# Sending every other weight piece from ScalarE's queue

### Which function is being tuned?

```python
def reference(x, a_w_in, a_sinks, a_w_out, ..., ln_g, ln_b, ffn_w_gate_up, ffn_w_down):
    y = swa_sink_attention(x, a_w_in[0], a_sinks[0], a_w_out[0])
    x = layer_norm(DEEPNORM_ALPHA * x + y, ln_g[0, 0], ln_b[0, 0])
    return layer_norm(DEEPNORM_ALPHA * x + swiglu_ffn(x, ffn_w_gate_up[0], ffn_w_down[0]), ln_g[0, 1], ln_b[0, 1])

def swiglu_ffn(x, w_gate_up, w_down):
    g, u = jnp.split(x @ w_gate_up, 2, axis=-1)
    return (jax.nn.silu(g) * u) @ w_down

def swa_sink_attention(x, w_in, sinks, w_out):
    q, k, v = jnp.split(x @ w_in, [Q_DIM, Q_DIM + KV_DIM], axis=-1)
    ...            # scores in blocks of 128 with ALiBi and a sink per head, softmax, times v
    return o.reshape(B, S, Q_DIM) @ w_out
```

### Which lines change?

The body of SyncE's loop becomes a function, send(engine, i). SyncE calls it for the even pieces, ScalarE for the odd ones; the waits ahead of a piece and its slot are the same. ScalarE's sends stand in its program between its other work: send_until(n) sends all odd pieces i with i - 8 < n that are still to be sent.

```diff
+        def send(engine, i):
+            if i == RAW - 1:
+                engine.wait_ge(w_used, KV_END + 1)
+            if i >= RAW:
+                engine.wait_ge(w_used, i - RAW + 1)
+            if i >= IN_FLIGHT:
+                ahead = i - IN_FLIGHT
+                engine.wait_ge(raw_in[ahead % RAW], 16 * (ahead // RAW + 1))
+            piece = STREAM[i]
+            engine.dma_start(raw[:, i % RAW, 0:piece.cols], source(piece)).then_inc(raw_in[i % RAW], 16)
...
-            for i, piece in enumerate(STREAM):
...
+            for i in range(0, len(STREAM), 2):
+                send(sp, i)
...
+            sent = [1]
+            def send_until(used):
+                while sent[0] < len(STREAM) and sent[0] - IN_FLIGHT < used:
+                    send(act, sent[0])
+                    sent[0] += 2
...
             act.dma_start(ln2_rows, ln2_in).then_inc(ln2_rows_in, 16)
+            send_until(KV_END + 1)
             kv_evac()
+            send_until(KV_END + 2)
             kt_evac()
             for c in range(KVH // 2):
+                send_until(Q_END[c] + 1)
                 q_evac(c)
+                send_until(Q_END[c] + 2)
                 q_cols(c)
-                exps(2 * c)
-                exps(2 * c + 1)
                 for g in (2 * c, 2 * c + 1):
+                    send_until(Q_END[c] + 3 + g % 2)
+                    exps(g)
+                for g in (2 * c, 2 * c + 1):
+                    send_until(Q_END[c] + 5 + 2 * (g % 2))
                     pt_evac(g)
+                    send_until(Q_END[c] + 6 + 2 * (g % 2))
                     o_evac(g)
...
+            send_until(O_END + 1)
             deviation(0)
             for c in range(FF_CHUNKS):
+                send_until(GU_END[c] + 1)
                 gu_evac(c)
+                send_until(GU_END[c] + 2)
                 silu(c)
             load_sqrt()
+            send_until(len(STREAM))
             deviation(1)
```

### What does the profiler show before the change?

One profiled execution on the slowest core, in us unless ns is written; L12 is line 12 of the kernel. 1 busy time (PEld: TensorE's weight loads), 2 busy tenths in 40 slices (PEclk: granted clock), 3 DMA queues, 4 the chain that ended last, 5 costly groups with the idle time before them and its releaser, 6 DMA issues.

```text
span 541.2 us, 3982 instructions; the slowest of 8 cores (538.3 to 541.2 us)
## 1 busy us (share of the span) xinstructions
PE 383.7 (71%) x1648; PEld 122.8 (23%) x1648; DVE 35.4 (7%) x113; ACT 31.9 (6%) x80; POOL 24.7 (5%) x46
## 2 busy tenths in 40 slices
PE   5999989976876776667567666566665766666663
PEld 1443425422221321112111111111111111111110
DVE  2000314104000000000000000000000000000003
ACT  0000313200010000000000000000000000000010
POOL 6830000000000000000000000000000000000000
PEclk9999989997999999999999899999999999999999
DMA  8999999999999999999999999999999999999992
GB/s 240 325 341 343 346 345 340 305 338 342 346 338 348 334 321 342 343 346 346 338 340 335 327 345 344 346 344 342 329 333 346 346 342 346 342 327 332 342 328 100
DMA packets 24937, 178.65 MB, mean 330 GB/s; under 512 B 2772, under 2 KB 2772, under 8 KB 3416
## 3 DMA queue, kind: packets, MB, share of 16 engines
q1 hardware_dynamic: 24912, 178.39, 97.2%
q10 hardware_dynamic: 8, 0.02, 0.0%
HBM read 177.87 MB, written 0.52 MB: 330 GB/s over the span
## 4 chain that ended last, share of the span: by engine, by line
DMA 96%; PE 1%; SPq 1%; DVE 1%; issue 0%; DVEq 0%
DMA raw<-in_w_gu 50%; DMA raw<-in_w_dn 23%; DMA raw<-in_w_out 9%; DMA raw<-in_w_q 9%; DMA raw<-in_w_end 4%; PE ps L566 1%; SPq L252 1%; PE ps L545 0%; DVE y_row L493 0%; DVE y_row L501 0%; DVE stats L441 0%; DVEq L106 0%; SPq L242 0%; PE ps L631 0%; SPq L241 0%
## 5 line engine op out<-in xcount | busy, mean ns | idle before, releaser
L545 PE MATMUL ps<-raw,x1t 128*64 128x512 f32 x704 | 174.6, 619 | 90.3 <-DMA raw<-in_w_gu 89.6
L554 PE MATMUL ps<-raw,hm 128*64 128x512 f32 x320 | 77.5, 604 | 39.7 <-DMA raw<-in_w_dn 39.6
L545 PEld LDWEIGHTS ps<-raw,x1t 128*64 128x64 f32 x704 | 45.1, 139 | 217.7 <-DMA raw<-in_w_gu 143.8
L554 PEld LDWEIGHTS ps<-raw,hm 128*64 128x64 f32 x320 | 20.3, 136 | 90.5 <-DMA raw<-in_w_dn 48.4
L554 PE MATMUL ps<-raw,o_cols 128*64 128x512 f32 x128 | 30.7, 601 | 5.2 <-DMA raw<-in_w_out 5.2
L545 PE MATMUL ps<-raw,head 128*64 128x512 f32 x128 | 31.1, 626 | 0.0
L480 DVE TENSOR_TENSOR hm<-sg,ps 128x256 f32<-128x256 f32 x11 | 4.6, 421 | 376.7 <-ACT sg L356 376.7
L349 ACT ACTIVATE gu_rows<-ps 128x512 f32<-128x512 f32 x11 | 6.6, 597 | 341.6 <-PE ps L545 341.6
L289 POOL TENSOR_SCALAR bias<-head 64x192 f32<-64x192 f32 x32 | 21.9, 684 | 5.6 <-DMA head<-in_head 3.1
L530 PE MATMUL ps<-raw 128*128 128x512 f32 x32 | 17.7, 705 | 2.8 <-DMA raw<-in_w_kv 2.8
L554 PEld LDWEIGHTS ps<-raw,o_cols 128*64 128x64 f32 x128 | 8.5, 136 | 22.4 <-issue 14.7
(11 more groups left out here) (74 smaller groups left out, 104.2 us busy)
## 6 DMA issues: line engine op xcount, KB each, us to landing
raw<-in_w_gu SPq DMA_DIRECT2D x88, 1024.0 KB, 24.8
raw<-in_w_dn SPq DMA_DIRECT2D x40, 1024.0 KB, 24.6
raw<-in_w_q SPq DMA_DIRECT2D x16, 1024.0 KB, 25.0
raw<-in_w_out SPq DMA_DIRECT2D x16, 1024.0 KB, 25.1
raw<-in_w_kv SPq DMA_DIRECT2D x4, 1024.0 KB, 16.1
raw<-in_w_end SPq DMA_DIRECT2D x3, 1024.0 KB, 24.1
raw<-in_x_halo SPq DMA_DIRECT2D x1, 1024.0 KB, 9.4
raw<-in_w_end SPq DMA_DIRECT2D x2, 512.0 KB, 22.1
```

What stands on the lines that cost most here:

```text
L545: step = nc.tensor.matmul(ps[half(h), bank, :], lhs(piece.part, b), slot[:, columns(2 * b + h)], start=first, stop=last)
L554: step = nc.tensor.matmul(ps[half(h), Y_BANKS[m], :], lhs, slot[:, columns(2 * h + m)], start=first, stop=last)
```

### What were the times without the change?

| | |
|---|---|
| time, median of 3 runs | 544.03 us (543.67 to 544.83) |
| the profiled execution | time 543.26 us, span of its slowest core 541.2 us |
| spans of the eight cores | 538.3 to 541.2 us |
| TensorE busy | 383.7 us (71% of the span) |
| ScalarE, VectorE, GpSimd busy | 31.9, 35.4, 24.7 us |
| moved by DMA | 178.65 MB, mean 330 GB/s |

### What happened to the run time?

New time over old: 1.0056, so slower.

The changed kernel takes 547.51 us (median of 4 runs, 546.37 to 548.58) where the kernel before takes 543.85 us (median of 4, 543.59 to 544.83) on the same chip. The ratio is 1.0056, 95% interval 1.0038 to 1.0075: slower by 0.56%, which is 3.0 us of 544; the two medians differ by 3.7 us. The profiled execution of the changed kernel took 548.58 us, the longest of its four; its cores span 542.0 to 546.6 us, against 538.3 to 541.2 us before. In it cores 4 to 7 had a mean granted clock of 0.80 to 0.84 and cores 0 to 3 one of 0.92 to 0.94.

The account below looks back on a forecast made before the run. The prediction took the weight stream to bound the kernel to about 530 us, its rate unchanged; up to 1 us gained at the start and about 1 us lost at the end cancel, giving 543.8 us, between 538 and 549 us.

Parts of the forecast that it names:

- the stream sets the time: From the first microseconds to about 530 us: the weight stream bounds the kernel, transfers being 96% of the chain that ended last.
- a second queue makes it no faster: Weight stream: no engine time is freed unless packets of two queues pass faster than one's; within 0.2% had chance 0.42.
- the term for the end: End of the stream: pieces land in pairs, not in turn, and may leave TensorE about 1 us more beyond 3.68 us.
- ScalarE's late sends cost nothing: Along the stream: a late send is free while its queue's other three pieces, or SyncE's four, keep the engines fed.
- the up to 1 us that earlier issue was to give back at the start: Start of the kernel: both queues can issue at once, a gain of up to 1 us.
- the sum: Start and end of the kernel: the two small terms cancel, 544.03 - 1 + 1 is 544 us.
- the strongest way to a slower time: Weight stream: HBM disturbance between two streams or ScalarE's sends falling behind softmax loses 1%, giving 549 us; slower had 0.28.

### Why was the prediction wrong?

The prediction said no change, 543.8 us, and gave slower a chance of 0.28. The time rose to 547.51 us, by 0.56% and clear of the noise. It lies within the stated range of 538 to 549 us by luck: the upper end stood for a stream slower by 1%, and the stream was longer by 0.8 us in 530 at most.

Main cause of the outcome: with two queues the last pieces no longer land one by one in the order in which TensorE takes them. They land in pairs, on seven of the eight cores of the first trace with the later one first. TensorE waits for a late piece of one queue while the next of the other lies there, and has three to five pieces left, instead of two, when the stream is all but over. From a core's last weight packet to its first output packet 6.5 us passed before, and 9.6 us in the mean after, so 3.1 us, where the loss is 3.0 us by the ratio and 3.7 us by the medians. With the last 16 pieces put back on one queue, and the other 153 still alternating, the time was that of the kernel before (553.75 against 553.43 us, ratio 1.0003, 0.9982 to 1.0023); with only the last 16 alternating the whole loss was there (557.68 us, ratio 1.0075, 1.0037 to 1.0113).

Right: that the stream sets the time, and that a second queue makes it no faster. The queues hold the 16 engines for 49.6% and 46.6% of the span, the one queue held them for 97.2%; the inner slices have like GB/s. The Trainium skill, page "DMA: Bandwidth & Descriptors", section "Issuing engines are not separate DMA queues", says that transfers run on the same 16 engines and interleave whoever starts them, and that a second issuer saves issue time alone. By that rule the time stays, and the trace agrees for the stream (96.2% and 97.2%).

Wrong in size, and the step that failed: the term for the end. It said that pieces would land in pairs and leave TensorE about 1 us more of work behind the stream. The mechanism was named, the term was 3.1 us. It had counted neither part of it:

- How much is left. The guess was about half a piece more. In the profile a piece is 8 matmul records, and after the last wait for a transfer there were 16 before (12 and then 4 on three cores). The changed kernel has 24 on five cores and 40 on three, one or three whole pieces more, because one queue lags the other and use is in order. At full clock 24 records took 5.37 us where 16 took 3.65. By an estimate from the landing times this part is some 2.5 us of the 3.1.
- What it costs. Landing in pairs turned 78 waits of up to 2.1 us for gate and up weights into 40 of up to 3.7 us. The granted clock, 0.99 between 200 and 500 us, was 0.90 there, and on the slowest core it fell to half, 0.51, in the last microseconds of matmuls, after 3.42 us of idling: 24 records took 7.07 us. In the middle of the stream that is free, since TensorE waits anyway; at the end it is paid in full. With constant matmuls put into the waits, after which the last 24 records ran at full speed on every core, the changed kernel took 555.07 us instead of 556.13 on a slower chip, where 3.4 us are lost. So the clock's part is a fifth, by the estimate, to a third of the loss, by this run.

Right for the stream alone: that ScalarE's late sends cost nothing, while the other pieces under way keep the engines fed. They did: the stream was at most 0.8 us longer, and the run with 153 alternating pieces bounds the cost of all that alternation does before the end at about 0.2%. But the prediction did not ask what a late send does to the order. In the first 125 us, where its attention work is, ScalarE sent pieces up to 24 us late, and that put its queue behind SyncE's by 1.5 to 4.8 us on six cores and 17 to 18 us on two. The lag hardly changed in the 400 us that followed, and it is what TensorE meets at the end. How much would be lost with both queues in step no run shows. In a second trace of the changed kernel, on another chip, core 5 had a lag of 0.3 us and its pieces landed in order, and still 7.9 us passed behind the stream instead of 6.5.

Wrong: the up to 1 us that earlier issue was to give back at the start. The first piece was there later, not earlier: TensorE began it at 19.25 us instead of 14.04. SyncE sends the first piece behind two other loads, while ScalarE's queue has next to nothing ahead of the second: this one landed at 14.47 us, and the first at 19.11 us (13.90 before). The delay does not show in the time: with one queue at the end alone it is still there, and the time is that of the kernel before, since TensorE catches up behind a full stream. So the sum, in which this gain was to cancel the end's loss, had nothing to set against it.

Wrong: the strongest way to a slower time, which was a stream slower by 1%, from HBM or from ScalarE. The stream's mean length over the cores was 529.46 us before and 530.25 us after in the two profiled executions; whether those 0.8 us belong to the change is open, and the run with one queue at the end alone makes it small. A slower end needs no slower stream.

### What carries over to other kernels?

In a kernel that is bound by a stream of transfers, look at what is left to do after the last one has landed: time lost earlier hid in the stream here, and that remainder did not. But a lag between two queues that arose early did not go away, and was met at the end. If the consumer takes pieces in a fixed order, send at least the last ones in that order through one queue (here the last 16 of 169 were enough). Read such a term from the end of the consumer's timeline, as pieces left after the last wait times their duration, at the clock that the waits leave it.

### What was not expected of the hardware?

With longer and fewer waits the granted clock was lower. On one core, between 200 and 500 us, it was 0.90 with 45 waits of over 0.1 us, 28 of them of 2 us or more and the longest 3.7 us, mostly between bursts of two pieces (3.65 us at full clock). It was 0.99 on the same core before, with 94 waits of up to 2.1 us, mostly between single pieces of 1.94 us, though the idle time was larger (105.2 us against 87.8 us). At the end of the kernel the fall came late: on the slowest core the clock was still 1.00 in the microsecond in which work began again, and 0.50 to 0.51 in the next three.

Two queues with equal numbers of transfers under way kept their distance. A lag of 17.9 us between them (the mean of pieces 41 to 59) was still 17.7 us 100 pieces later, near the end of the stream, and one of 2.3 us was 2.9 us; over the eight cores of the first trace it changed by at most 0.8 us, and in a second trace of the changed kernel, on another chip, by at most 2.5 us. On the two cores with the largest lag SyncE's last weight packet ended 5.5 and 4.0 us before ScalarE's.
